# Retention's scores and value product as hi/lo triples

## The edit

Queries, keys, values and decayed scores are each split into an upper float32r part and the rest, and every score and value product is made as three float32r matmuls. The rotated queries and keys are now kept in `rqk_f`, copied by ScalarE and subtracted by VectorE. Per head VectorE gets 13 more subtractions (four of 128x256, the others of 128x512), ScalarE five more copies. TensorE waits for all of `rv_lo` and for the upper parts of two score tiles before the value product starts, which makes all upper products first and those with `rs_lo` last. The normalised output goes to `ro` of its own in place of `rv`. New tensors share memory with others that are not live then. The counts of semaphore steps per loop turn, and new allocations, are left out of the diff.

```diff
@@ -2091,29 +2109,41 @@
             for j in range(2):
                 rows_product(pe, [[ps[4 + t][:, :]] for t in ALL], zt_hi, zt_lo, range(4 * j, 4 * j + 4),
                              j == 0, j == 1, "proj_ps" if j else None)
-            pe.eng.wait_ge(on("rqk"), pe.takes("rqk", 2))
+            pe.eng.wait_ge(on("rqk"), pe.takes("rqk", 4))
             for st in range(2):
                 for f in range(2):
-                    ins = T.matmul(ps[st][:, :], rqk[:, 1, f, st * P:(st + 1) * P], rqk[:, 0, f, :],
-                                   start=f == 0, stop=f == 1)
+                    k, q = (slice(None), 1, f, slice(st * P, (st + 1) * P)), (slice(None), 0, f, slice(None))
+                    ins = three(ps[st][:, :], rqk[k], rqk_lo[k], rqk[q], rqk_lo[q], f == 0, f == 1)[1]
                 ins.then_inc(on("rs_ps"), pe.gives("rs_ps"))
             for st in range(2):
                 for f in range(2):
                     c = SEQ + st * P
-                    ins = T.matmul(ps[2][:, st * SEQ:(st + 1) * SEQ], rqk[:, 1, f, c:c + P],
-                                   rqk[:, 0, f, SEQ:2 * SEQ], start=f == 0, stop=f == 1)
+                    k, q = (slice(None), 1, f, slice(c, c + P)), (slice(None), 0, f, slice(SEQ, 2 * SEQ))
+                    ins = three(ps[2][:, st * SEQ:(st + 1) * SEQ], rqk[k], rqk_lo[k], rqk[q], rqk_lo[q], f == 0,
+                                f == 1)[1]
             ins.then_inc(on("rs_ps"), pe.gives("rs_ps"))
             pe.eng.wait_ge(on("rv"), pe.takes("rv", 4))
-            pe.eng.wait_ge(on("rs"), pe.takes("rs", 2))
+            pe.eng.wait_ge(on("rqk"), pe.takes("rqk", 4))
+
+            def keys_of(t):
+                keys = [(st, slice(t * P, (t + 1) * P), st) for st in range(2)]
+                if t >= NT:
+                    keys += [(2, slice(st * SEQ + (t - NT) * P, st * SEQ + (t - NT + 1) * P), NT + st)
+                             for st in range(2)]
+                return keys
+
+            pe.eng.wait_ge(on("rqk_c"), pe.takes("rqk_c", 8))
             for t in ALL:
                 if t == NT:
-                    pe.eng.wait_ge(on("rs"), pe.takes("rs"))
-                keys = [(rs[:, st, t * P:(t + 1) * P], st) for st in range(2)]
-                if t >= NT:
-                    keys += [(rs[:, 2, st * SEQ + (t - NT) * P:st * SEQ + (t - NT + 1) * P], NT + st)
-                             for st in range(2)]
-                for n, (s_, v) in enumerate(keys):
-                    ins = T.matmul(ps[4 + t][:, :], s_, rv[:, v, :], start=n == 0, stop=n == len(keys) - 1)
+                    pe.eng.wait_ge(on("rqk_c"), pe.takes("rqk_c"))
+                for n, (m, q, v) in enumerate(keys_of(t)):
+                    T.matmul(ps[4 + t][:, :], rs_hi[:, m, q], rv[:, v, :], start=n == 0, stop=False)
+                    T.matmul(ps[4 + t][:, :], rs_hi[:, m, q], rv_lo[:, v, :], start=False, stop=False)
+            pe.eng.wait_ge(on("rs"), pe.takes("rs", 3))
+            for t in ALL:
+                keys = keys_of(t)
+                for n, (m, q, v) in enumerate(keys):
+                    ins = T.matmul(ps[4 + t][:, :], rs_lo[:, m, q], rv[:, v, :], start=False, stop=n == len(keys) - 1)
                 ins.then_inc(on("pv_ps"), pe.gives("pv_ps"))
             rows_product(pe, [[ps[t][:, :]] for t in ALL], zt_hi, zt_lo, range(4), True, False, None)
             hi, lo = unit_slot(pe, 1)
@@ -2131,7 +2161,7 @@
             for t in ALL:
                 pe.eng.wait_ge(on("ro"), pe.takes("ro"))
                 for f in range(4):
-                    ins = T.transpose(ps[4 + t][:, hs(f)], rv[:, t, hs(f)], ident)
+                    ins = T.transpose(ps[4 + t][:, hs(f)], ro[:, t, hs(f)], ident)
                 ins.then_inc(on("rt_ps"), pe.gives("rt_ps"))
             pe.eng.wait_ge(on("rg"), pe.takes("rg", 4))
             if last_head:
@@ -2163,10 +2193,17 @@
                 for f in range(2):
                     act_copy(rqk[:, n, f, 0:SEQ], ps[2 * n + f][:, 0:SEQ]).then_inc(
                         on("rqk_c"), act.gives("rqk_c"))
+            for n in range(2):
+                act.eng.wait_ge(on("r_arg"), act.takes("r_arg", 2))
+                act_copy(rqk[:, n, :, SEQ:2 * SEQ], rqk_f[:, n, :, SEQ:2 * SEQ]).then_inc(
+                    on("rqk_c"), act.gives("rqk_c"))
             act.eng.wait_ge(on("proj_ps"), act.takes("proj_ps"))
             split_hi(act)
             for t in ALL:
                 act_copy(rv[:, t, :], ps[4 + t][:, :]).then_inc(on("rv"), act.gives("rv"))
+            for m in range(3):
+                act.eng.wait_ge(on("r_arg"), act.takes("r_arg"))
+                act_copy(rs_hi[:, m, :], rs[:, m, :]).then_inc(on("rqk_c"), act.gives("rqk_c"))
             split_hi(act)
             split_hi(act)
             for t in ALL:
@@ -2229,7 +2266,11 @@
             for n in range(2):
                 dve.eng.wait_ge(on("rqk_c"), dve.takes("rqk_c", 2))
                 for f in range(2):
-                    x, out_ = ps[2 * n + f], rqk[:, n, f, SEQ:2 * SEQ]
+                    ins = V.tensor_tensor(rqk_lo[:, n, f, 0:SEQ], ps[2 * n + f][:, 0:SEQ],
+                                          rqk[:, n, f, 0:SEQ].bitcast(F32), ALU.subtract)
+                ins.then_inc(on("rqk"), dve.gives("rqk"))
+                for f in range(2):
+                    x, out_ = ps[2 * n + f], rqk_f[:, n, f, SEQ:2 * SEQ]
                     cos = rope[:, R_COS + SEQ * f:R_COS + SEQ * (f + 1)]
                     sin = rope[:, R_SIN + SEQ * f:R_SIN + SEQ * (f + 1)]
                     V.tensor_tensor(out_, x[:, SEQ:2 * SEQ], cos, ALU.mult).then_inc(
@@ -2239,17 +2280,29 @@
                                                 sin[hi_:hi_ + 64, :], ALU.mult).then_inc(
                                                     on("v_step"), dve.gives("v_step"))
                     dve.eng.wait_ge(on("v_step"), dve.given("v_step"))
-                    V.tensor_tensor(out_, out_, rtmp[:, 0, :], ALU.add).then_inc(
-                        on("rqk" if f else "v_step"), dve.gives("rqk" if f else "v_step"))
-                    dve.eng.wait_ge(on("rqk" if f else "v_step"), dve.given("rqk" if f else "v_step"))
+                    V.tensor_tensor(out_, out_, rtmp[:, 0, :], ALU.add).then_inc(on("r_arg"), dve.gives("r_arg"))
+                    dve.eng.wait_ge(on("r_arg"), dve.given("r_arg"))
+            for n in range(2):
+                dve.eng.wait_ge(on("rqk_c"), dve.takes("rqk_c"))
+                x = (slice(None), n, slice(None), slice(SEQ, 2 * SEQ))
+                V.tensor_tensor(rqk_lo[x], rqk_f[x], rqk[x].bitcast(F32), ALU.subtract).then_inc(
+                    on("rqk"), dve.gives("rqk"))
             split_lo(dve)
+            for t in ALL:
+                dve.eng.wait_ge(on("rv"), dve.takes("rv"))
+                V.tensor_tensor(rv_lo[:, t, :], ps[4 + t][:, :], rv[:, t, :].bitcast(F32), ALU.subtract).then_inc(
+                    on("rqk"), dve.gives("rqk"))
             for st in range(2):
                 dve.eng.wait_ge(on("rs_ps"), dve.takes("rs_ps"))
                 stt(rs[:, st, :], ps[st][:, :], RDK ** -0.5, wd[:, st, :], ALU.mult, ALU.mult).then_inc(
-                    on("rs"), dve.gives("rs"))
+                    on("r_arg"), dve.gives("r_arg"))
             dve.eng.wait_ge(on("rs_ps"), dve.takes("rs_ps"))
             stt(heads(rs[:, 2, :], 2), heads(ps[2][:, :], 2), RDK ** -0.5, wd[:, :, 0:SEQ],
-                        ALU.mult, ALU.mult).then_inc(on("rs"), dve.gives("rs"))
+                        ALU.mult, ALU.mult).then_inc(on("r_arg"), dve.gives("r_arg"))
+            for m in range(3):
+                dve.eng.wait_ge(on("rqk_c"), dve.takes("rqk_c"))
+                V.tensor_tensor(rs_lo[:, m, :], rs[:, m, :], rs_hi[:, m, :].bitcast(F32), ALU.subtract).then_inc(
+                    on("rs"), dve.gives("rs"))
             if last_head:
                 dve.eng.wait_ge(on("y_add"), dve.given("y_add"))
                 dve.eng.wait_ge(on("xc_in"), dve.takes("xc_in", 16))
@@ -2274,12 +2327,12 @@
             dve.eng.wait_ge(on("pow_out"), dve.takes("pow_out"))
             for t in ALL:
                 c = 12 * t
-                tsc(rv[:, t, :], ps[4 + t][:, :], rsm[:, c + 6:c + 7], rsm[:, c + 8:c + 9],
+                tsc(ro[:, t, :], ps[4 + t][:, :], rsm[:, c + 6:c + 7], rsm[:, c + 8:c + 9],
                             ALU.subtract, ALU.mult).then_inc(on("v_step"), dve.gives("v_step"))
             dve.eng.wait_ge(on("v_step"), dve.given("v_step"))
             for t in ALL:
                 dve.eng.wait_ge(on("rg"), dve.takes("rg"))
-                V.tensor_tensor(rv[:, t, :], rv[:, t, :], rg[:, t, :], ALU.mult).then_inc(
+                V.tensor_tensor(ro[:, t, :], ro[:, t, :], rg[:, t, :], ALU.mult).then_inc(
                     on("ro"), dve.gives("ro"))
             for t in ALL:
                 dve.eng.wait_ge(on("rt_hi"), dve.takes("rt_hi"))
```

(34 more changed lines are left out.)

## The program it belongs to

```python
scores = jnp.einsum('bhcd,bhsd->bhcs', qc, kc) * intra
out = (jnp.einsum('bhcs,bhse->bhce', scores, vc)
       + jnp.einsum('bhcd,bhde->bhce', qc * q_dec, state))
...
q_l = axial_rope(q_l, ang_row, ang_col)
k_l = axial_rope(k_l, ang_row, ang_col)
_, o_lf = retention_chunk_scan(q_l, k_l, v_l, log_gamma[0], s_f, True)
_, o_lb = retention_chunk_scan(flip(q_l), flip(k_l), flip(v_l), log_gamma[1], s_b, True)
y_lat = finish(o_lf + flip(o_lb), g_l)
...
# finish: layer norm over the head's 512 columns, times silu(g), times w_o
```

## The kernel as it stood

| | |
|---|---|
| median of three runs | 1994.41 us |
| profiled execution | 1997.46 us, span 1995.7 us |
| TensorE matmul (PE) busy | 1939.3 us, 97% |
| VectorE (DVE) busy | 1255.7 us, 63% |
| ScalarE (ACT) busy | 856.1 us, 43% |
| mean granted TensorE clock | 0.993 |
| score matmuls, 512 and 256 columns | 32 records each |
| value product matmuls, 512 columns | 96 records |

### Its profile

How to read it: one execution, slowest core, us unless ns; L and a number is a source line. 1 busy time by engine, 2 the same in 40 slices (tenths; PEclk the granted TensorE clock), 3 DMA queues, 4 the chain that set the end, 5 groups by cost and what they waited for, 6 DMA issues and landing times.

```text
span 1995.7 us, 34686 instructions
## 1 busy us (share of the span) xinstructions
PE 1939.3 (97%) x13771; PEld 1644.4 (82%) x13771; DVE 1255.7 (63%) x2073; ACT 856.1 (43%) x1426; POOL 183.0 (9%) x188
## 2 busy tenths in 40 slices
PE   9999999999899999999999999999999999998997
PEld 8766999797569988787887878998888798677986
DVE  6666887576578865544545478444445844867667
ACT  5442665354336645232322325323222433854442
POOL 2022000002010001000000005000000430303000
PEclk9999999999999999999999999999999999999999
DMA  9589665465977656222222132332332363636662
GB/s 257 169 317 300 189 191 200 138 189 187 341 229 215 189 191 204 74 95 64 85 84 84 64 85 94 118 105 84 105 100 90 87 154 100 91 89 200 190 189 85
DMA packets 328078, 300.59 MB, mean 151 GB/s; under 512 B 35142, under 2 KB 248466, under 8 KB 327968
## 3 DMA queue, kind: packets, MB, share of 16 engines
q1 hardware_dynamic: 322960, 283.22, 46.9%
q0 software_dynamic: 5008, 15.82, 2.4%
HBM read 297.85 MB, written 1.15 MB: 150 GB/s over the span
## 4 chain that ended last, share of the span: by engine, by line
PE 84%; DVE 7%; DMA 3%; ACT 2%; issue 2%; POOL 1%; SPq 1%; DVEq 0%; POOLq 0%; ACTq 0%
PE ps L447 25%; PE ps L449 25%; PE ps L448 24%; DMA raw<-in_ada_w 2%; PE ps L2116 2%; PE ps L607 1%; DVE w_lo L429 1%; DMA nb<-in_nat_rpb 1%; DVE npr L2692 1%; PE ps L2097 1%; ACT xf L1811 1%; PE ps L2563 1%; PE ps L495 0%; SPq L2517 0%; PE ps L666 0%
## 5 line engine op out<-in xcount | busy, mean ns | idle before, releaser
L429 DVE TENSOR_TENSOR w_lo<-raw,w_hi 128x1024 fp32r<-128x1024 f32 x428 | 532.6, 1286 | 316.2 <-ACT w_hi L422 316.0
L422 ACT ACTIVATE w_hi<-raw 128x1024 fp32r<-128x1024 f32 x428 | 429.0, 1052 | 519.5 <-PE ps L447 438.6
L447 PE MATMUL ps<-zt_hi,w_hi 128*128 128x256 f32 x1216 | 337.7, 278 | 5.3 <-DVE zt_lo L1824 3.1
L449 PE MATMUL ps<-zt_hi,w_lo 128*128 128x256 f32 x1216 | 336.6, 277 | 0.0
L448 PE MATMUL ps<-zt_lo,w_hi 128*128 128x256 f32 x1216 | 336.6, 277 | 0.0
L447 PE MATMUL ps<-xt_hi,w_hi 128*128 128x256 f32 x864 | 240.0, 278 | 1.9 <-DVE w_lo L429 1.8
L449 PE MATMUL ps<-xt_hi,w_lo 128*128 128x256 f32 x864 | 239.5, 277 | 0.0
L448 PE MATMUL ps<-xt_lo,w_hi 128*128 128x256 f32 x864 | 239.5, 277 | 0.0
L447 PEld LDWEIGHTS ps<-zt_hi,w_hi 128*128 128x128 f32 x1216 | 228.8, 188 | 8.2 <-DVE zt_lo L1824 4.2
L448 PEld LDWEIGHTS ps<-zt_lo,w_hi 128*128 128x128 f32 x1216 | 228.3, 188 | 0.5
L449 PEld LDWEIGHTS ps<-zt_hi,w_lo 128*128 128x128 f32 x1216 | 228.4, 188 | 0.0
(11 more groups left out here) (392 smaller groups left out, 3285.7 us busy)
## 6 DMA issues: line engine op xcount, KB each, us to landing
raw<-in_mlp_w SPq DMA_DIRECT2D x128, 512.0 KB, 4.4
raw<-in_ada_w SPq DMA_DIRECT2D x96, 512.0 KB, 7.1
raw<-in_w_up SPq DMA_DIRECT2D x88, 512.0 KB, 5.0
raw<-in_w_in SPq DMA_DIRECT2D x56, 512.0 KB, 5.1
raw<-in_ret_w_in SPq DMA_DIRECT2D x48, 512.0 KB, 4.3
raw<-in_w_down SPq DMA_DIRECT2D x44, 512.0 KB, 4.2
raw<-in_nat_w_in SPq DMA_DIRECT2D x24, 512.0 KB, 5.1
raw<-in_w_out SPq DMA_DIRECT2D x16, 512.0 KB, 7.3
```

What stands on the lines that cost most here:

```text
L422: nc.scalar.activation(w_hi[:, t, w], raw[:, s, w], ACT.Copy).then_inc(on("w_hi"), act.gives("w_hi"))
L429: nc.vector.tensor_tensor(w_lo[:, t, w], raw[:, s, w], w_hi[:, t, w].bitcast(F32), ALU.subtract).then_inc(on("w_split"), dve.gives("w_split"))
L447: first = nc.tensor.matmul(out_ap, l_hi, r_hi, start=start, stop=False)
L449: return first, nc.tensor.matmul(out_ap, l_lo, r_hi, start=False, stop=stop)
```

## Forecast, written ahead of the run

TensorE was taken to bound the kernel where the change acts; about 3.3 us of new waiting against 2.06 us saved per head made about 5 us over four heads, so 1999.6 us, range 1995.5 to 2004.5.

## Measured

Run time went up by 0.84%.

The changed kernel took 2012.26 us (median of four runs, 2004.56 to 2017.11) against 1994.9 us before (four runs): ratio 1.0084, 95% interval 1.0059 to 1.0109. It is slower by about 17 us, outside the range that was forecast.

The account below looks back on a forecast made before the run.

Parts of the forecast that it names:

- A triple is cheaper than a float32 product: On TensorE at 512 columns: three matmuls 0.69 us against 0.86; a head's 12 value products fall from 10.3 to about 8.24 us.
- The value product has to wait for VectorE and ScalarE: Before each head's value product, new splitting on VectorE and ScalarE adds about 3.3 us of waiting, against 2.06 us saved.
- three handoffs: Between engines ahead of the value product: estimated at 0.2 to 0.3 us together, putting its start near 939.8 us.
- The split of queries and keys fits beneath the value projection: In each head, this split should run hidden under TensorE's value projection, narrowly in the last head; no size given.
- Net 1.2 to 1.3 us per head: Loss per head from about 3.3 us new waiting against 2.06 us saved; about 5 us for four heads.
- The strongest way to the other side: VectorE's and ScalarE's new work never holds TensorE; 2.7 us per head saved, about 1983.5 us; chance 0.07 faster by over 0.2%.

## Looking back

### Why the prediction was wrong

The forecast said slower, 1999.6 us, by 5 us; it came out slower by 17.4 us, and by 14.0 us in a second measurement. The main cause of the measured outcome: the change puts VectorE's and ScalarE's splitting ahead of the value product, so that TensorE stands idle some 3.7 us in each of the four heads (14.9 us in all, against 12.4 us that the triples save), and behind each of these waits its clock runs at 1.2 instead of 2.4 GHz for a while. With matmuls that nobody reads filling the wait, and everything else as changed, the kernel took 1996.77 us instead of 2007.15: about 10 us of the loss are the clock (10.4 by the medians, 7.6 by the ratios to the kernel before, 1.0063 and 1.0025, whose intervals do not meet).

Point by point:

- *A triple is cheaper than a float32 product* (0.69 against 0.86 us at 512 columns): right. The matmuls of the value product run 0.23 us apart at full clock, and the 36 of a head make 8.2 us where float32 took 10.30. With the scores (4.2 us, where 5.2 stood; a saving of 0.7 us or more was forecast) a head saves about 3.1 us, 12.4 us in four.
- *The value product has to wait for VectorE and ScalarE*: right. The forecast let the product start about 3.3 us later behind the first score matmul than before; it started 2.9 us later (8.04 against 5.16 us in the second head), and TensorE stood idle 3.7 us, since the scores ended sooner. The durations taken for the new subtractions (2.48 us for four) and for two score tiles (1.28) were met exactly. The forecast's own terms add up to some 3.0 us and not to 3.3; and its three handoffs, put at 0.2 to 0.3 us from no row, add nothing: from the end of the weight split at 937.27 us, steps of 2.48, 1.28 and 0.64 us reach to 941.67, and the product starts at 941.58.
- *The split of queries and keys fits beneath the value projection*: right. TensorE's only wait in the mixer that counts is the one for the upper part of the decayed scores.
- *"Net 1.2 to 1.3 us per head"*: this is the step that failed. It priced the wait at its length and the matmuls behind it at full clock. Without the clock's fall it would even have been a little high: from the first score matmul to the gate's projection a head takes 16.6 us with the wait filled, where it took 15.7 before, and this kernel measured 3.6 us over the kernel before. What was missing is a term for what an idle TensorE does next: the value product lasted 10.1 to 11.2 us in the changed kernel instead of 8.5, and this stretch of a head 18.2 to 19.3.
- *The strongest way to the other side*, that the new work finds room without holding TensorE: this can be had by the order of the work, with its amount unchanged. With the split of the gate's first weight unit (which TensorE needs only behind the value product) moved ahead of the values and VectorE's subtractions interleaved with the score tiles, the same products took 1985.65 against 1997.06 us.

One account holds for all kernels. Besides those named above, there was one with only the scores as triples, and one that is the kernel before with six unread subtractions on VectorE added, which hold back its float32 value product. The waits are those of TensorE in the mixer, read from the profile (the filled one with 4 times 3.43 us of filling); what the triples save is 12.4 us, or 4 us where only the scores are triples; the rest is left for the clock. The last column is read from the profiles alone: the four stretches from the first score matmul to the second matmul of the gate's projection, 62.8 us before, without the rest of the kernel and its spread. Of the changed kernel the first profile is of the fastest of four executions, the second of the slowest of six.

| kernel | waits | less saved | measured against before | left over | four heads, against before |
|---|---|---|---|---|---|
| as changed | 14.9 | +2.5 | +17.4 and +14.0 | 14.9 and 11.5 | +11.0 and +14.0 |
| wait filled with matmuls | 13.7 + 1.2 | +2.5 | +3.6 | 1.1 | +3.6 |
| split moved ahead | 4.5 | -7.9 | -7.3 | 0.6 | -6.8 |
| split ahead, interleaved | 0.5 | -11.9 | -11.4 | 0.5 | -10.7 |
| scores alone | 2.7 | -1.3 | +1.5 (by the ratio -4.8 to +1.8) | 2.8 | -0.2 |
| float32, wait alone | 15.6 | +15.6 | +26.9 | 11.3 | +26.3 |

The measured differences are uncertain by 2.6 to 5 us, so that agreement to within 1 us is in part luck. Only the two kernels with idle stretches of 3.7 to 4.0 us per head have more than 10 us left over. In their profiles the granted clock of the mixer's 390 us is 0.98 and 0.96 (the changed kernel's two) and 0.97; summed over windows of 14 to 18 us around the waits, some 8, 13 and 12 us of full clock are missing, some of them within the waits, where they cost nothing. In the kernels with the wait filled or shortened it is 1.00, with all the triples in place, and in the kernel whose products are all float32 it fell: the fall goes with the idle time and needs no triple. That the wait comes from the order of ScalarE's and VectorE's work is shown by the kernel in which one line of ScalarE's program was moved, and VectorE's half of that split with it: waits from 14.9 to 4.5 us, time from 2007.15 to 1985.83 us.

The Trainium skill, in TensorE: Matmul & The Clock Gate, section Why this matters for your kernels, names idle gaps between matmul bursts as what takes the engine back to its lower clock in mid-kernel. The trace agrees: behind idle gaps of 3.7 us the changed kernel's value product began in steps of 0.43 us, about half its rate, and where the same wait was filled with matmuls the mixer's clock read 1.00.

Left open: why the clock fell within the wait in one profiled execution of the changed kernel and, in three of four heads, only with the product in the other, behind waits of the same length; and of the 17.4 us of the first measurement, some 3 us more than the second one shows, a difference that their intervals (1.0059 to 1.0109 and 1.0042 to 1.0084) leave within the noise.

### What to carry to other kernels

On an engine that is never idle, price a new wait twice: its length, and what the work behind it costs if the clock falls; here the second price, about 10 us, was nearly as large as the whole saving of 12.4, while waits of up to 1.8 us in the kernel with the split moved cost their length alone. Before giving up a cheaper form of the products, look at which of the new helpers really have to stand ahead of them: one split that was not needed yet held the chain for about 2.4 us a head (2.36 us on VectorE), and moving it turned a loss of 14 us into a gain of 7. Where a wait can't be removed, matmuls into a free PSUM bank can keep the clock up; here they were worth about 10 us.

### What the runs showed of the hardware

- The clock can fall while TensorE still waits: 0.82 over the 3.4 us of idle time ahead of the last head's product in the first profile of the changed kernel, 1.00 ahead of the first head's. Either way the product behind it ran in part at half rate.
- The price goes with which of the two it is. Where the wait read 1.00, the changed kernel's value product lasted 10.1 to 10.2 us (three heads), and the float32 one behind the added wait 12.3 (one head). Where it read 0.80 to 0.85, they lasted 11.1 to 11.2 (five heads) and 13.3 us (three heads). At full clock they take 8.5 and 10.5 us.
- The times of single executions spread whether the clock falls or not: over 12.6 and 12.9 us in the two measurements of the changed kernel, over 16.7 us in 29 runs of the kernel before.
- A float32 matmul of 512 columns costs 0.86 us at full clock (12 in 10.30 us) and three float32r ones 0.69 us (0.23 us apart), so on TensorE alone the hi/lo triple is the cheaper of the two.
